# First loads split, expert row loads on another queue, and layer 0's modulation products inside the delta-rule mixer

## What was changed

`start` loads only the constants `ident` and `ones`, `x`, the gain of the first norm and two weight units; `start_rest` issues the rest during the first norm (SyncE) and the first projection (ScalarE), and `turn_rest` turns it after that projection. The raw tokens and rows now lie in the tensor that later holds the gates. The three blocks of `gdn_scalars` become one, with modulation chunks 0 to 4 in it; chunks 5 to 8 and 9 to 11 go into the inverse blocks of the two groups; `modulation_columns` follows the second group, and the modulation stage of `second_block` goes. In `experts`, the loads of token rows move from SyncE to ScalarE, right after the copy that frees their buffer.

```diff
+MOD_CHUNKS = ((0, 1, 2, 3, 4), (5, 6, 7, 8), (9, 10, 11))
+
+
+def modulation_chunk(kit, pe, used, b, bank):
+
+    units = [kit.feed.arrive(pe, (DC, WIDE)) for _ in range(2)]
+    at = (b % 4) * P
+    for k in range(DC):
+        for g in range(4):
+            last = pe.matmul(bank[32 * g:32 * g + 32, at:at + P], kit.cond[:, k, :],
+                             units[g // 2][:, k, (g % 2) * P:(g % 2 + 1) * P], start=k == 0, stop=k == DC - 1)
+            if k == DC - 1 and g in (1, 3):
+                last.then_inc(used, 1)
+
+
...
         @block.sync
         def _(sp):
+            kit.feed.run(sp, used, [j + 1 for j in range(2 * len(chunks))])
             sp.wait_ge(zeroed, 1)
             for r in range(MOST_ROWS // P):
                 sp.dma_start(kit.token_rows[r * P:(r + 1) * P, :], zero[:, :]).then_inc(kit.rows_zeroed, 16)
...
+            pe.wait_ge(cond_ready, 2)
+            for b in chunks:
+                if b == chunks[-1]:
+                    pe.wait_ge(g_ready, 1)
+                    pe.matmul(totals, kit.c("ones"), g[:, 0, :], start=True, stop=True)
+                    pe.matmul(sums[:, 0, :], kit.c("tri_f"), g[:, 0, :], start=True, stop=True)
+                    pe.matmul(sums[:, 1, :], kit.c("tri_f"), g[:, 1, :], start=True, stop=True).then_inc(sums_ready, 1)
+                modulation_chunk(kit, pe, used, b, kit.bank[4 + b // 4])
 
...
+            act.wait_ge(used, 8)
+            act.copy(staged[:, 0, :], kit.bank[4][:, :]).then_inc(drained, 1)
+            act.wait_ge(used, 10)
+            act.copy(staged[:, 1, 0:P], kit.bank[5][:, 0:P]).then_inc(drained, 1)
+
...
+            @block.sync
+            def _(sp):
+                kit.feed.run(sp, mod_used, [j + 1 for j in range(2 * len(chunks))])
 
...
+                for b in chunks[0:2]:
+                    modulation_chunk(kit, pe, mod_used, b, bank_of(b))
                 below(0, 0)
                 below(0, 1)
+                later = list(chunks[2:])
                 for level in range(1, 7):
                     for t in range(2):
                         below(level, t)
+                    if level in (3, 5) and later:
+                        b = later.pop(0)
+                        modulation_chunk(kit, pe, mod_used, b, bank_of(b))
...
+                act.wait_ge(mod_used, 2 * len(chunks))
+                for q in sorted({b // 4 for b in chunks}):
+                    at = [(b % 4) * P for b in chunks if b // 4 == q]
+                    act.copy(kit.staged[:, q, at[0]:at[-1] + P], bank_of(4 * q)[:, at[0]:at[-1] + P]).then_inc(mod_drained, 1)
...
+def start(kit, inp, const, rows, x, x_out):
+
+
+    with stage(kit.nc, "rows_zeroed", "const_loaded", "x_loaded", "gain_loaded") as (block, rows_zeroed, const_loaded, x_loaded, gain_loaded):
+        assert CONST_AT["ident"] == (0, P) and CONST_AT["ones"] == (P, P)
+        name, first, count, tile, row = PIECES[0]
+        assert name == "ln_pre_mix" and count == DC and row == 0
+
+        @block.sync
+        def _(sp):
+            sp.dma_start(kit.const[:, 0:FIRST_CONST], const[:, 0:FIRST_CONST]).then_inc(const_loaded, 16)
+            sp.dma_start(x[:, :, :], inp["x"][0].rearrange("(t p) d -> p t d", p=P)).then_inc(x_loaded, 16)
+            kit.feed.first(sp, range(2))
+            sp.wait_ge(const_loaded, 16)
+            sp.wait_ge(x_loaded, 16)
+
+        @block.vector
+        def _(dve):
+            dve.memset(rows[:, :, :], 0.0).then_inc(rows_zeroed, 1)
+
+        @block.scalar
+        def _(act):
+            act.wait_ge(rows_zeroed, 1)
+            act.dma_start(rows[row:row + count, tile, :], rows_of(name, inp[name])[first:first + count]).then_inc(gain_loaded, 16)
+            act.wait_ge(gain_loaded, 16)
+    turn(kit, [([x[:, t, (c + j) * P:(c + j + 1) * P] for j in range(2) for t in range(2)], x_out(c)) for c in range(0, DC, 2)]
+         + [([rows[0:DC, 0, :]], kit.vec[:, 0:DC])])
+
+
+def start_rest(kit, inp, const, rows, ctx, small):
+
+    def sync(sp):
+        kit.feed.first(sp, range(2, SLOTS))
+        sp.dma_start(kit.const[:, FIRST_CONST:KEPT_WORDS], const[:, FIRST_CONST:KEPT_WORDS]).then_inc(kit.rest_loaded, 16)
+        sp.dma_start(ctx[:, :, :], inp["ctx_2"][0].rearrange("(t p) d -> p t d", p=P)).then_inc(kit.rest_loaded, 16)
+        sp.dma_start(kit.const_first[:, :], const[:, KEPT_WORDS:CONST_WORDS]).then_inc(kit.rest_loaded, 16)
+
+    def scalar(act):
+        for name, first, count, tile, row in PIECES[1:]:
+            act.dma_start(rows[row:row + count, tile, :], rows_of(name, inp[name])[first:first + count]).then_inc(kit.rest_loaded, 16)
+        for name, (tensor, src) in small.items():
+            act.dma_start(tensor[:, :, :] if len(tensor.shape) == 3 else tensor[:, :], src).then_inc(kit.small_loaded, 16)
+        act.wait_ge(kit.rest_loaded, 16 * (len(PIECES) - 1 + 3))
+
+    return sync, scalar
+
+
+def turn_rest(kit, rows, ctx, ctx_out):
+
+    groups = []
+    for a in range(0, VTILES, 4):
+        b = min(a + 4, VTILES)
+        groups.append(([rows[:, t, :] for t in range(a, b)], kit.vec[:, a * P:b * P]))
+    groups += [([ctx[:, t, (c + j) * P:(c + j + 1) * P] for j in range(2) for t in range(2)], ctx_out(c)) for c in range(0, DC, 2)]
+    turn(kit, groups)
 
 
...
-        rmsnorm(kit, h, [(slice(0, SEQ), lambda c: u[:, c, :], lambda c: kit.col("ln_pre_mix", c), None, None)])
+        rmsnorm(kit, h, [(slice(0, SEQ), lambda c: u[:, c, :], lambda c: kit.col("ln_pre_mix", c), None, None)], loads=rest[0])
...
+            rest_turned()
...
             for h0 in (0, 4):
-                gdn_group(kit, h0, qkv, scal, ob)
+                gdn_group(kit, h0, qkv, scal, ob, MOD_CHUNKS[1 + h0 // 4])
+            modulation_columns(kit, kit.staged, kit.mod, 0)
...
+    mod = kpn(inp["mod_w_2"][0])
+    for chunks in MOD_CHUNKS:
+        feed.plan(1, 2 * len(chunks), wide(mod, 2 * WIDE * chunks[0]))
...
-                    at = (u - 8) // SLOTS
-                    if (u - 8) % SLOTS == 0 and at >= BY_PRODUCTS:
-                        if at == BY_PRODUCTS:
-                            sp.wait_ge(rows_written, 16 * 2 * NT)
-                        sp.wait_ge(x_turned, at)
-                        load_rows(sp, at)
...
+                    if not by_products(at + 1):
+                        if isinstance(at, int) and at + 1 == BY_PRODUCTS:
+                            act.wait_ge(rows_written, 16 * 2 * NT)
+                        load_rows(act, at + 1)
...
-        with ExitStack() as m2:
-            staged = m2.enter_context(kit.sb("mod_staged", [P, 3, 512]))
-            sync, tensor, drain = modulation_programs(kit, cond, staged)
-            with stage(nc, "units_used", "copied") as (block, used, copied):
-                @block.sync
-                def _(sp):
-                    sync(sp, used)
-
-                @block.tensor
-                def _(pe):
-                    tensor(pe, used)
-
-                @block.scalar
-                def _(act):
-                    drain(act, used, copied)
-            modulation_columns(kit, staged, mod, 0)
```

More of the change, by code:

```diff
@@ L200, in arrive, with first @@
         return self.buf[:, slot, 0:k * n].rearrange("p (k n) -> p k n", k=k)
-    def first(self, sp):
+    def first(self, sp, units):
         _, per, source = self.plans[0]
-        for j in range(min(SLOTS, per)):
+        for j in units:
             self.load(sp, source(0, j))
@@ L263, in __init__ @@
         self.small_loaded = hold(nc.semaphore("small_loaded"))
+        self.rest_loaded = hold(nc.semaphore("rest_loaded"))
         self.token_rows = nc.dram_tensor("token_rows", (MOST_ROWS, D), F32, kind="Internal").ap()
@@ L510, in _, with project_loop @@
                 drain(act, ready, evacuated, step)
-def project_loop(kit, x, T, iterations, evacuate):
+def project_loop(kit, x, T, iterations, evacuate, beside):
     nc = kit.nc
@@ L545, in _ @@
                     evacuate(dve, i, n, kit.bank[n % 4][:, 0:T]).then_inc(evacuated, 1)
+        @block.scalar
+        def _(act):
+            beside(act)
 def project_down(kit, x, T, unit_ktiles, evacuate, engine="vector", before=None):
@@ L1093, in gdn_scalars @@
     b0 = kit.bank[0][:, 0:32].rearrange("p (t n) -> p t n", t=2)
+    sums = kit.bank[1][:, 0:16].rearrange("p (t n) -> p t n", t=2)
+    totals = kit.bank[1][:, 16:24]
+    cond, staged, chunks = kit.cond, kit.staged, MOD_CHUNKS[0]
     zero = mem.enter_context(kit.sb("zero_rows", [P, D]))
-    with stage(nc, "ba_ready", "beta_ready", "zeroed", "v") as (block, ba_ready, beta_ready, zeroed, vsem):
+    e, one, ln = [mem.enter_context(kit.sb(n, [P, 2, HEADS])) for n in ("sp_e", "sp_u", "sp_w")]
+    with stage(nc, "cond_zeroed", "cond_ready", "used", "drained", "ba_ready", "beta_ready", "raw_ready", "abs_ready", "e_ready", "one_plus", "log_ready",
+               "g_ready", "sums_ready", "copied", "exp_ready", "zeroed", "v") as (
```

(125 more changed lines are left out.)

## The computation

```python
def first_block(x, ...):                       # then second_block(result, ...)
    u = rms_norm(h, ln_pre_mix); proj = u @ w_in
    ...                                        # attention y_a; causal conv; delta rule:
    g_log = -exp(a_log) * softplus(a_b + dt_bias); beta = sigmoid(b_b)
    o_b = gated_delta_rule(qb, kb, vb, g_log, beta)
    ...                                        # gates, w_out, FFN, per-layer embedding
def second_block(x, c, ctx, c_ctx, ...):
    m_l, m_c = silu(c) @ mod_w[l] + mod_b[l], silu(c_ctx) @ mod_w[l] + mod_b[l]   # six vectors each
    hl = rmsnorm(xl, norm_mix_g[l]) * (1 + m_l[1]) + m_l[0]
    ...                                        # mixer, then
    xl = xl + m_l[5] * moe(hl, router_w, router_b, moe_w_gate[l], moe_w_up[l], moe_w_down[l])
```

## The kernel as it stood

| | before |
|---|---|
| median of 3 runs | 2893.12 us (2892.88 to 2895.7) |
| profiled execution, its own time | 2891.57 us |
| its span in the trace | 2889.7 us |
| busy: TensorE / weight loads / VectorE / ScalarE | 2450.0 / 1660.3 / 1120.7 / 527.0 us |
| bytes moved by DMA, mean rate | 486.70 MB, 168 GB/s |
| mixer, 373 to 520 us: DMA rate | 1 GB/s |
| modulation stage, 954 to 1021 us: TensorE busy, DMA rate | 33.35 us, 340 GB/s |

### Its profile

The page is one execution under the profiler, slowest core; times in us unless marked ns, Lnnn a source line. Parts: engine busy times, 40 slices in busy tenths (PEclk is TensorE's granted clock), DMA queues, the critical chain, the costliest instruction groups (busy, mean ns, idle before and its releaser), DMA issues. The chain is left out here.

```text
span 2889.7 us, 35668 instructions
## 1 busy us (share of the span) xinstructions
PE 2450.0 (85%) x14206; PEld 1660.3 (57%) x14206; DVE 1120.7 (39%) x2401; ACT 527.0 (18%) x1030; POOL 48.9 (2%) x45
## 2 busy tenths in 40 slices
PE   4998867879996569999875979999969998789886
PEld 3887767768885434454863444444437556644443
DVE  1266134220002039994565034544440544223223
ACT  1032311000001010013310021111121655121111
POOL 0000022000000000000000000000000000000000
PEclk9999889989997789999877979999979999889997
DMA  5442410334433832554002229998952212569993
GB/s 183 145 146 99 159 42 1 103 102 144 148 117 120 294 114 73 189 175 175 1 0 98 77 98 373 370 370 286 385 194 70 88 44 73 211 248 377 372 359 111
DMA packets 303694, 486.70 MB, mean 168 GB/s; under 512 B 12802, under 2 KB 183732, under 8 KB 303412
## 3 DMA queue, kind: packets, MB, share of 16 engines
q1 hardware_dynamic: 296768, 477.35, 47.0%
q0 software_dynamic: 1728, 6.29, 0.6%
q10 hardware_dynamic: 5044, 0.93, 0.2%
HBM read 468.28 MB, written 16.25 MB: 168 GB/s over the span
## 5 line engine op out<-in xcount | busy, mean ns | idle before, releaser
L1741 PE MATMUL bank<-hn,weights 128*128 128x512 f32 x640 | 279.9, 598 | 8.8 <-PEq L164 8.8
L1741 PEld LDWEIGHTS bank<-hn,weights 128*128 128x128 f32 x640 | 121.7, 191 | 159.7 <-issue 159.6
L2877 PE MATMUL bank<-hn,weights 128*128 128x512 f32 (+1 forms) x512 | 175.3, 501 | 20.8 <-ACT forget L2788 18.0
L1814 DVE SCALAR_TENSOR_TENSOR conv_sum<-mixer_then_weights_ahead,vec,conv_sum 128x572 f32<-128x572 f32 x240 | 174.8, 808 | 0.0
L481 PE MATMUL bank<-u,weights 128*128 128x256 f32 x768 | 171.8, 381 | 1.3 <-PEq L164 1.3
L2465 PE MATMUL bank<-hn,expert_out 64*128 64x512 f32 (+1 forms) x656 | 158.3, 560 | 12.9 <-DVE x_both L3024 8.2
L3023 DVE SCALAR_TENSOR_TENSOR x_both<-bank,mod,x_both 128x256 f32<-128x256 f32 x184 | 88.2, 480 | 197.0 <-PE bank L2465 196.8
L2454 PE MATMUL bank<-weights,gathered 128*64 128x256 f32 x1344 | 161.3, 383 | 1.4 <-issue 1.4
L481 PEld LDWEIGHTS bank<-u,weights 128*128 128x128 f32 x768 | 145.7, 191 | 25.5 <-issue 6.5
L1375 PE MATMUL bank<-u,weights 128*128 128x256 f32 x704 | 154.7, 383 | 4.6 <-PEq L164 4.6
L2877 PEld LDWEIGHTS bank<-hn,weights 128*128 128x128 f32 x512 | 98.3, 195 | 90.4 <-issue 62.1
(11 more groups left out here) (496 smaller groups left out, 3376.2 us busy)
## 6 DMA issues: line engine op xcount, KB each, us to landing
weights<-in_mod_w SPq DMA_DIRECT2D x48, 1024.0 KB, 8.8
weights<-in_moe_w_gate SPq DMA_DIRECT2D x42, 1024.0 KB, 11.3
weights<-in_moe_w_up SPq DMA_DIRECT2D x42, 1024.0 KB, 12.3
weights<-in_moe_w_down SPq DMA_DIRECT2D x42, 1024.0 KB, 12.6
weights<-in_w_in SPq DMA_DIRECT2D x36, 1024.0 KB, 4.8
weights<-in_ab_w_in SPq DMA_DIRECT2D x20, 1024.0 KB, 5.1
mixer_then_weights_ahead<-in_moe_w_gate SPq DMA_DIRECT2D x20, 1024.0 KB, 12.2
mixer_then_weights_ahead<-in_moe_w_up SPq DMA_DIRECT2D x20, 1024.0 KB, 13.3
```

Source lines behind the costliest of these rows:

```text
L1741: last = pe.matmul(tile_bank(n)[:, :], unit[:, k, lane * P:(lane + 1) * P], hn[:, k, :], start=k == 0, stop=k == DC - 1)
L1814: ins = dve.scalar_tensor_tensor(s, x, w, s, ALU.mult, ALU.add)
L2877: last = pe.matmul(bank, units[key][:, k, lane * P:(lane + 1) * P], hn[:, k, cols], start=k == 0, stop=k == DC - 1)
```

## Forecast, written ahead of the run

The change was taken to act where the kernel waits for transfers or block ends, not where TensorE is full. Terms of minus 66, plus 27, plus 11, minus 16 and minus 4 sum to minus 48: 2845 us, range 2823 to 2867.

## Measured

The kernel now needs 3.0% less time.

The changed kernel takes 2806.21 us (median of 4, 2803.4 to 2807.56) against 2893.04 (median of 4, 2892.88 to 2895.7): ratio 0.9697, 95% interval 0.968 to 0.9713. That is 87 us less, where 48 were forecast and the range ended at 2823.

A forecast was written before the change was run, and what follows sets the result against it.

The forecast's parts named there:

- the expert rows on ScalarE's queue: In the experts, loads of token rows issued from ScalarE's queue instead of SyncE's: a few microseconds, minus 4 us.
- The modulation stage: Between first block's last addition and second block's gains: all 72 us go, column turn costs about 5 in mixer, minus 66.
- The scalar stage of the mixer: In the mixer, zero writes queue behind ten unit loads at 2.7 us each, so the stage ends later: plus 27 us.
- The seven chunks in the inverse: Modulation chunks among the inverse's levels mostly add their own time to an engine nearly full there: plus 11 us.
- The start: First matmul near 7 us, projection near 29 as remaining loads stretch the norm's block, later turn gives back 5: minus 16.
- The way to slower: Norm's block held, start gains nothing, twelve chunks cost 3.5 us each plus 30 of transfer waits: about 2925 us; slower 0.03.

## Review

### Why the prediction was wrong

The direction was right and the size was not: 2806 us against 2845, and a lower bound of 2823. The main cause of the miss of 39 us is the token rows' own queue, forecast at 4 us and worth 26.6: with the row loads alone put back on SyncE the kernel took 2832.8 us. The gain of 87 us as a whole has three sources. The move of the modulation products is worth 37 us (with this part alone the kernel took 2857.4): the modulation stage of 71.2 us is gone, and the mixer takes back 40. The short first loads are worth 17.5 us (with them put back, 2823.7), the rows' queue 26.6. That is 81; the other 6 no single run accounts for. By the same runs the miss is 23 us of rows, 9 of the moved products (37 against a forecast of 28), 1.5 of the start, and those 6.

- **The step that failed: "the expert rows on ScalarE's queue: a few microseconds, minus 4".** No row was read for it. The waits of TensorE in the kernel before show 24.2 us in layer 1 and 4.6 in layer 0 in which the turn of an item's rows waited for their load. The rows' buffer is free only once the former item's rows are turned, so issue, queueing and landing of a load lie in the loop from item to item: 16.9 of 17.6 us in one cycle of layer 1. On SyncE, behind unit loads, the pair of loads took 6.8 us to issue in that cycle and landed 11.3 us (median) after the start of an issue; on ScalarE 1.1 and 6.3, and the loop takes 14.6 us in most items. With only the row loads put back, 24.0 us of such waits came back; with SyncE made to wait for the turns as before while ScalarE kept the loads, nothing changed (2807.3 us). So it is the queue, not the order of SyncE's waits. The term was too small by 23 us by the run, and by 26 by the two traces, where the experts of both layers are 30.4 us shorter: the larger part of the miss either way. The waits also had a price beyond their length: in layer 1's experts the same 1764 matmuls kept TensorE busy for 260.2 us at a mean granted clock of 0.96 with the waits and for 250.3 at 1.00 without. With the row loads put back it was 259.5 at 0.96 again. Against that, 7.8 us of waits for unit loads came in, so that the 25.4 us gained there equal the 24.2 us of row waits only by chance.
- **The modulation stage, minus 66 with the column turn (the products turned into columns, now in the mixer).** Near: 71.2 us went, the column turn costs 2.5, so minus 68.7.
- **The scalar stage of the mixer, plus 27 because the zero writes queue behind ten unit loads.** Right in mechanism, 4 too much: plus 23.3 in the trace of the changed kernel, plus 20 to 26 in the other traces with the same stage. SyncE's queue holds the block: the five chunks are done at 346.2 us, the stage ends at 373.3. With the zero writes moved out, under the next block's work on the decay rows, the stage lasted 32.2 us instead of 51.9 and the kernel took 2788.9 us, 17 less: some 20 us of the stage are the zero writes behind the unit loads; the products, which stayed in it, are not what holds it so long.
- **The seven chunks in the inverse, plus 11.** Near: plus 14.3 for the two groups of heads. A pair of chunks at the head of the block took 5.4 us and a later one 1.95.
- **The start, minus 16.** The first matmul near 7 us was right (7.26). That the remaining loads would "stretch the norm's block" and hold the projection until 29 us was wrong: SyncE had issued them by 21.1 us, and the projection began at 23.9, 26.0 earlier than before. Turning the remaining rows later gave back 2.6, not 5, so 23.4 us were saved by the scalar stage. With the first loads put back the kernel lost 17.5 us in the medians and 20.3 in the span, so the 16 may have been nearer than the trace says; how much of the 23 lasts is left open within the spread of the runs.
- **The way to slower (2925 us) did not come about.** It needed the norm's block to be held, every chunk to cost 3.5 us, and 30 us of waits for transfers on top; the block was not held, and the twelve chunks together kept TensorE busy for 29.4 us, 1.95 to 3.64 each.

The Trainium skill, in "DMA: Bandwidth & Descriptors", section "Queues, rings and completion order", says that each DMA engine takes turns among the queues that have work, a packet at a time. The trace is in line with it, though it does not show the turns: a small load in a queue of its own landed after 6.3 us instead of 11.3 while the unit loads went on. The Trainium skill, in "Trainium Kernel Development and Optimization", section "Key Constraints", says that issuing from several engines only saves issue time. Here the measurement goes further: the second load of each pair, issued in about 0.6 us on either queue, landed 10.0 to 11.7 us after the start of its issue on SyncE's queue and 5.8 to 7.3 on ScalarE's.

### What to carry to other kernels

A transfer whose buffer is freed by its own consumer puts its whole latency into the loop; give it a queue that no bulk transfers use, and look in the waits for the small loads before pricing such a move as small. A wait inside a busy stretch can cost more than its length: read the granted clock beside it. Where blocks end only when the issuing engine has issued everything, bulk writes behind bulk loads set the block's end: put them in a block that has idle transfer time (17 us here). When work moves from a stage bound by transfers to one with idle transfers, price what else is queued there: with the zero writes out, the scalar stage went from 51.9 to 32.2 us with all five chunks still in it.

### What was unexpected of the hardware

- Behind unit loads, two loads of 128 KB kept SyncE's issue busy for 6.2 to 7.2 us in most items of layer 1, nearly all of it in the first of the two; the same two took ScalarE 1.1 us. Whatever SyncE issues next waits for that. What holds the issue is not shown.
- The 17 zero writes of 8.9 MB, at the same place in the program, took 19.87 us of issue in the changed kernel, 14.35 with the first loads put back, and 21.83 in the run in which only SyncE's waits for the turned rows were put back. This last kernel is the same program as the changed one up to the experts, so some microseconds of this stage are spread from execution to execution.
- The first matmul came at 7.26 us though two 1 MB units were issued behind `x` and its constants: it waited for the 1.2 MB it needs, at the head of the queue (`x` landed 5.0 us after its issue at 1.19), and not for the units.
